# The squared-ReLU MLP as seven block products instead of eight, with its activations staged through DRAM

**Trace summary.** The page is one execution under the profiler, slowest core; times in us unless marked ns, Lnnn a source line. Parts: engine busy times, 40 slices in busy tenths (PEclk is TensorE's granted clock), DMA queues, the critical chain, the costliest instruction groups (busy, mean ns, idle before and its releaser), DMA issues. The chain is left out here.

```text
span 2759.5 us, 53612 instructions
## 1 busy us (share of the span) xinstructions
PE 2627.3 (95%) x22262; PEld 2436.0 (88%) x22262; DVE 1286.0 (47%) x2218; ACT 865.5 (31%) x1636; POOL 706.2 (26%) x564
## 2 busy tenths in 40 slices
PE   8999999999978996999989999999999999999998
PEld 8999999998967784666668999988999999999998
DVE  6989989413134445556543452244333323324233
ACT  5323111112223333677743122144221121120232
POOL 2222212223144331222115225201522211222241
PEclk9999999999969797999999999999999999999999
DMA  5122363322286646445235441152111111111111
GB/s 190 47 70 55 101 108 93 92 88 84 73 277 214 219 132 211 135 151 181 93 137 185 132 168 47 62 194 97 46 39 46 47 46 46 47 46 46 47 54 64
DMA packets 149348, 290.38 MB, mean 105 GB/s; under 512 B 28356, under 2 KB 97160, under 8 KB 146354
## 3 DMA queue, kind: packets, MB, share of 16 engines
q1 hardware_dynamic: 137586, 255.49, 29.4%
q0 software_dynamic: 11520, 31.47, 3.6%
HBM read 245.94 MB, written 51.93 MB: 108 GB/s over the span
## 5 line engine op out<-in xcount | busy, mean ns | idle before, releaser
L147 POOL TENSOR_TENSOR mlp_w_low<-mlp_w_raw,mlp_w_high 128x1024 fp32r<-128x1024 f32 x66 | 159.2, 2412 | 614.5 <-ACT mlp_w_high L143 614.5
L147 POOL TENSOR_TENSOR in_w_low<-in_w_raw,in_w_high 128x1024 fp32r<-128x1024 f32 x59 | 147.1, 2494 | 545.5 <-ACT in_w_high L143 545.5
L373 PE MATMUL in_psum<-x_high,in_w_high 128*128 128x352 f32 x1416 | 266.5, 330 | 21.1 <-DVE x_low L568 11.1
L2917 PE MATMUL mlp_psum<-mlp_in,mlp_w_high 128*128 128x352 f32 x1536 | 264.9, 324 | 0.0
L373 PEld LDWEIGHTS in_psum<-x_high,in_w_high 128*128 128x128 f32 x1416 | 237.2, 191 | 29.2 <-issue 14.8
L373 PE MATMUL in_psum<-x_low,in_w_high 128*128 128x352 f32 x1416 | 259.9, 325 | 0.0
L373 PE MATMUL in_psum<-x_high,in_w_low 128*128 128x352 f32 x1416 | 258.6, 324 | 0.0
L143 ACT ACTIVATE mlp_w_high<-mlp_w_raw 128x1024 fp32r<-128x1024 f32 x66 | 70.0, 1061 | 589.3 <-PE mlp_psum L2917 589.3
L2917 PEld LDWEIGHTS mlp_psum<-mlp_in,mlp_w_high 128*128 128x128 f32 x1536 | 251.2, 189 | 0.2
L373 PEld LDWEIGHTS in_psum<-x_low,in_w_high 128*128 128x128 f32 x1416 | 235.9, 190 | 0.0
L373 PEld LDWEIGHTS in_psum<-x_high,in_w_low 128*128 128x128 f32 x1416 | 234.4, 189 | 0.0
(11 more groups left out here) (514 smaller groups left out, 4803.1 us busy)
## 6 DMA issues: line engine op xcount, KB each, us to landing
mlp_w_raw<-in_w_mlp SPq DMA_DIRECT2D x64, 512.0 KB, 3.5
in_w_raw<-in_w_in SPq DMA_DIRECT2D x59, 512.0 KB, 4.2
gdnp_page_ring<-in_cache_cmp POOLq DMA_DIRECT2D x128, 128.0 KB, 4.9
gdnp_page_ring<-in_cache_cmp SPq DMA_DIRECT2D x128, 128.0 KB, 5.4
u_scratch<-stage SPq DMA_DIRECT2D x28, 528.0 KB, 5.2
aux<-u_scratch SPq DMA_DIRECT2D x24, 528.0 KB, 4.1
nsa_ring<-in_cache_slc SPq DMA_DIRECT2D x90, 128.0 KB, 4.0
nsa_ring<-in_cache_slc POOLq DMA_DIRECT2D x70, 128.0 KB
```

The costliest lines, as they stand in the source:

```text
L147: self.nc.gpsimd.tensor_tensor(self.low[:, i % 2, 0:k * P], self.raw[:, i % 2, 0:k * P], self.high[:, i % 2, 0:k * P].bitcast(F32), ALU.su ...
L373: return mm(psum[:, e % 2, n, 0:WN], w[:, i % 2, c * P:(c + 1) * P], a[:, c, n * WN:(n + 1) * WN], start=x == 0 and c == 0, stop=x == 2 an ...
L2917: return mm(psum[:, e % 2, n, 0:WN], w[:, i % 2, c * P:(c + 1) * P], a(c)[:, column(n)], start=x == 0 and c == 0, stop=x == 2 and c == CHU ...
```

**Starting point.**

| | before |
|---|---|
| time, median of three | 2766.21 us |
| time of the profiled execution | 2761.14 us |
| its span | 2759.5 us |
| TensorE busy | 2627.3 us, 95% |
| VectorE busy | 1286.0 us, 47% |
| ScalarE busy | 865.5 us, 31% |
| GpSimd busy | 706.2 us, 26% |
| mean granted TensorE clock | 0.969 |
| DMA | 290.38 MB, 105 GB/s |

**Task.**

```python
def sq_relu_mlp(h, w1, w2):
    return jnp.square(jax.nn.relu(h @ w1)) @ w2
...
        xp = xp + sq_relu_mlp(rmsnorm(xp, norm_mlp[l]), w_ff1[l], w_ff2[l])
...
        xs = xs + sq_relu_mlp(rmsnorm(xs, norm_mlp[l]), w_ff1[l], w_ff2[l])
    y_prompt = rmsnorm(xp, norm_final)
    y_sample = rmsnorm(xs, norm_final)
```

**Modification.** The activations of the MLP become a 2 x 2 block matrix: two halves of the channels by two halves of the columns (528). So do a pair of weight tiles: two tiles of 128 output channels, 16 tiles apart, by two halves of the contracted channels. Sums and differences of the blocks (Winograd's form of Strassen's algorithm) give each pair by seven block products. One such product, a unit, has 3 x 4 x 2 = 24 matmuls of 264 columns. There are 16 pairs for the up product and 16 for the down product, so 32 x 7 = 224 units with 5,376 matmuls, where there were 64 tiles with 4,608 matmuls of 352 columns.

GpSimd makes four sums of weight blocks for each pair and the rest of seven rounded blocks. VectorE puts the seven products of a pair together, applies the ReLU and a factor for each token (now ahead of the square), and makes the four sums of hidden blocks that the down product needs. All up pairs come first; their seven hidden blocks per pair go to a new DRAM tensor of 4 x 7 x 4 tiles of 128 x 528. The down product has four groups of four pairs. Ahead of each group its 28 tiles are loaded again into the halves of the operand tiles that the units before them have left, ScalarE rounds them, and VectorE makes their rests. At the start the seven operands of the up product are made from `x` by ScalarE and VectorE. The final norm's sums go through PSUM at the end for two column halves, and the result is scaled in four blocks behind them.

```diff
+def output_and_mlp(nc, t, o, ones, ident, gains, x, ring, first, second_space, low_end, hidden):
+
+    PRODUCTS, UP_PAIRS, PAIRS = 7, 16, 32
+    B11, B21, T2, T1, T3, B22, T4 = range(PRODUCTS)
+    HW, CW, KH, LOOK = W // 2, W // 4, CHUNKS // 2, 3
+    OUT_ORDER = [h * KH + c for c in range(KH) for h in range(2)]
...
+    STEPS_DOWN = ["x11", "x11_end", "u2", "x12_u", "x12", "x22", "u3", "x22_end", "x21_u", "x12_end", "x21_end"]
...
+    sequence = [("unit", u) for u in range(PRODUCTS * PAIRS)]
+    sequence[4:6] = [("rows", 0), ("unit", 4), ("spread", 0), ("unit", 5), ("spread", 1)]
...
         @block.sync
         def _(sp):
+            def load_pair(p):
+                if p < PAIRS:
+                    for tile in range(2):
+                        if p >= 2:
+                            sp.wait_ge(*((a_split, PRODUCTS * (p - 1)) if tile else (s_made, 4 * (p - 1))))
+                        elif p == 1 and tile == 0:
+                            sp.wait_ge(ring.split, CHUNKS)
+                        sp.dma_start(raw(p, tile), t["w_mlp"][2 * p + tile]).then_inc(a_in[2 * (p % 2) + tile], 16)
+
+            def store(p, k, src, name):
+                if name in SQUARED:
+                    sp.wait_ge(hidden_squared, 4 * p + SQUARED.index(name) + 1)
+                else:
+                    sp.wait_ge(up_step, at_step(p, name))
+                sp.dma_start(hidden[p // 4, k, p % 4], src).then_inc(stored[k], 16)
+
+            def load_b(p, k):
+                if p >= UP_PAIRS - 1 and p % 4 == 3 and p < PAIRS - 1:
+                    g = (p + 1 - UP_PAIRS) // 4
+                    sp.wait_ge(unit_done, PRODUCTS * p + k + 1)
+                    sp.wait_ge(stored[k], 16 * 4 * (g + 1))
+                    for c in range(KH):
+                        sp.dma_start(b_raw(k, c), hidden[g, k, c]).then_inc(b_in[k], 16)
+
             for i in range(2, 4):
...
+            for p in range(PAIRS):
+                for k in range(PRODUCTS):
+                    if p < UP_PAIRS:
+                        if k == 1:
+                            store(p, B11, h11, "h11")
+                        if k == 4:
+                            store(p, B22, h22, "h22")
+                        if k == 6:
+                            for which, src, name in ((T1, t1, "t1"), (T3, t3, "t3"), (T2, t2, "t2"), (B21, h21, "h21"), (T4, t4, "t4")):
+                                store(p, which, src, name)
+                    load_b(p, k)
...
+            def make_s(p, i):
+                a11, a12 = raw(p, 0)[:, 0:KH * P], raw(p, 0)[:, KH * P:D]
+                a21, a22 = raw(p, 1)[:, 0:KH * P], raw(p, 1)[:, KH * P:D]
+                if i == 0:
+                    pool.wait_ge(a_in[2 * (p % 2) + 1], 16 * (p // 2 + 1))
+                    if p:
+                        pool.wait_ge(a_split, PRODUCTS * (p - 1) + 5)
+                    G.tensor_tensor(s_space[:, :], a21, a22, ALU.add).then_inc(s_made, 1)
+                elif i == 1:
+                    pool.wait_ge(s_made, 4 * p + 1)
+                    if p:
+                        pool.wait_ge(a_split, PRODUCTS * (p - 1) + 6)
+                    G.tensor_tensor(s_late[:, :], s_space[:, :], a11, ALU.subtract).then_inc(s_made, 1)
+                elif i == 2:
+                    pool.wait_ge(a_split, PRODUCTS * p + 4)
+                    G.tensor_tensor(s_space[:, :], a11, a21, ALU.subtract).then_inc(s_made, 1)
+                else:
+                    pool.wait_ge(s_made, 4 * p + 2)
+                    G.tensor_tensor(s_late[:, :], a12, s_late[:, :], ALU.subtract).then_inc(s_made, 1)
+
+            def rest(u):
+                if u >= PRODUCTS * PAIRS:
+                    return
+                p, k = divmod(u, PRODUCTS)
+                pool.wait_ge(a_rounded, u + 1)
+                G.tensor_tensor(a_low(u), a_source(p, k), a_high(u).bitcast(F32), ALU.subtract).then_inc(a_split, 1)
+                for i in {0: (0, 1), 3: (2, 3)}.get(k, ()):
+                    make_s(p, i)
+
...
+                if p >= LAST_GROUP:
+                    for (b, n), after in final_after.items():
+                        if after == k:
...
+            def unit(u):
+                p, k = divmod(u, PRODUCTS)
+                pe.wait_ge(a_rounded, u + 1)
+                for wait in bank_free("unit", u):
+                    pe.wait_ge(*wait)
+                operands = lambda x_, c: ((a_low if x_ == 2 else a_high)(u)[:, c * P:(c + 1) * P], (b_low if x_ == 1 else b_high)(k, c))
+
+                def one(x_, c, n, start, stop):
+                    a, b = operands(x_, c)
+                    return mm(sums_of(u)[:, n, :], a, b[:, n * CW:(n + 1) * CW], start=start, stop=stop)
+
+                if p == 0:
+                    for c in range(KH):
+                        pe.wait_ge(in_split, in_number[k, c])
+                        for x_ in range(3):
+                            if c == 0 and x_ == 2:
+                                pe.wait_ge(a_split, u + 1)
+                            for n in range(2):
+                                end = one(x_, c, n, x_ == 0 and c == 0, x_ == 2 and c == KH - 1)
+                else:
+                    if p >= UP_PAIRS and p % 4 == 0:
+                        pe.wait_ge(b_split, KH * (PRODUCTS * ((p - UP_PAIRS) // 4) + k + 1))
+                    for n in range(2):
+                        for x_ in range(3):
+                            if n == 0 and x_ == 2:
+                                pe.wait_ge(a_split, u + 1)
+                            for c in range(KH):
+                                end = one(x_, c, n, x_ == 0 and c == 0, x_ == 2 and c == KH - 1)
+                end.then_inc(unit_done, 1)
...
+            for kind, i in sequence:
+                if kind == "unit":
+                    unit(i)
+                    continue
+                for wait in bank_free(kind, i):
...
+            def high(u):
+                if u >= PRODUCTS * PAIRS:
+                    return
+                p, k = divmod(u, PRODUCTS)
+                if k in (2, 3, 4, 5):
+                    act.wait_ge(s_made, 4 * p + {2: 2, 3: 1, 4: 3, 5: 4}[k])
+                else:
+                    act.wait_ge(a_in[2 * (p % 2) + (k == 6)], 16 * (p // 2 + 1))
+                if u >= 4:
+                    act.wait_ge(unit_done, u - 3)
+                act.activation(a_high(u), a_source(p, k), ACT.Copy).then_inc(a_rounded, 1)
...
+            def high_of_b(u):
+                if u < 0:
+                    return
+                p, k = divmod(u, PRODUCTS)
+                if p >= UP_PAIRS - 1 and p % 4 == 3 and p < PAIRS - 1:
+                    act.wait_ge(b_in[k], 16 * KH * ((p + 1 - UP_PAIRS) // 4 + 1))
+                    for c in range(KH):
+                        act.activation(b_high(k, c), b_raw(k, c), ACT.Copy).then_inc(b_rounded, 1)
...
+            def hidden_step(p, name):
+                unit = PRODUCTS * p
+                plus = lambda to, a, b: V.tensor_tensor(to, a, b, ALU.add).then_inc(up_step, 1)
+                minus = lambda to, a, b: V.tensor_tensor(to, a, b, ALU.subtract).then_inc(up_step, 1)
+                if name == "h11_sum":
+                    dve.wait_ge(unit_done, unit + 2)
+                    dve.wait_ge(copied, 2 * p + 1)
+                    if p:
+                        dve.wait_ge(stored[B11], 16 * p)
+                    plus(in_halves(h11), in_halves(partial), sums_of(unit + 1))
+                elif name == "u2":
+                    dve.wait_ge(unit_done, unit + 3)
+                    if p == 0:
+                        dve.wait_ge(copied, 1)
+                    plus(in_halves(h12), in_halves(partial), sums_of(unit + 2))
+                elif name == "u3":
+                    dve.wait_ge(unit_done, unit + 5)
+                    dve.wait_ge(up_step, at_step(p, "u2"))
+                    if p:
+                        dve.wait_ge(stored[B21], 16 * p)
+                    plus(in_halves(h21), in_halves(h12), sums_of(unit + 4))
+                elif name == "u4":
+                    dve.wait_ge(copied, 2 * p + 2)
+                    dve.wait_ge(up_step, at_step(p, "u3"))
+                    plus(h12, h12, h22)
+                elif name == "h22_sum":
+                    dve.wait_ge(up_step, at_step(p, "u4"))
+                    plus(h22, h22, h21)
+                elif name == "h12_sum":
+                    dve.wait_ge(unit_done, unit + 6)
+                    plus(in_halves(h12), in_halves(h12), sums_of(unit + 5))
+                elif name == "h21_sum":
+                    dve.wait_ge(unit_done, unit + 7)
+                    plus(in_halves(h21), in_halves(h21), sums_of(unit + 6))
+                elif name[4:] == "relu":
+                    h, n = {"h11": (h11, 0), "h22": (h22, 1), "h12": (h12, 1), "h21": (h21, 0)}[name[:3]]
+                    dve.wait_ge(up_step, at_step(p, name[:3] + "_sum"))
+                    if p == 0:
+                        dve.wait_ge(total_ready, n + 1)
```

(164 more changed lines are left out.)

486 lines of the change are left out of this document (294 added, 192 removed).

**After the run.** New time over old: 1.0076, so slower.

The change makes the kernel slower: 2783.43 us (median of four runs, 2782.2 to 2783.99) against 2764.56 us for the kernel before beside it. The ratio is 1.0076, with a 95% interval of 1.0064 to 1.0088, so the loss is 18.9 us. The profiled executions differ by 2781.2 - 2759.5 = 21.7 us of span.

A forecast was written before the change was run, and what follows sets the result against it. The prediction took TensorE to bound the kernel where the change acts. Its terms, 68 - 12 - 12 - 8 - 4 = 32 us gained, gave 2734 us, with a range of 2690 to 2785 us.

The forecast's parts named there:

- TensorE bounds the kernel, and the shorter matmuls save 68 us: MLP products: removing 4,608 matmuls at 0.163 us (751 us) and adding 5,376 at 0.127 us (683 us) gains 68 us.
- The splits ahead of each down group cost some 8 us over all: Down product: VectorE's 28 splits of reloaded hidden tiles ahead of each down group cost some 8 us over all.
- The prediction's own way to the other side: Exclusion sets the pace: 25 us per up pair, 10 us per reload, 2813 us; slower by over 0.2% had chance 0.20.
- The up pairs lose 0.5 to 1 us each: 16 up pairs: 22.2 us of mutually exclusive VectorE and GpSimd work against 21.3 us per pair loses some 12 us.
- Preparing the operands delays the first pair by 12 us: Start of the up product: preparing the first operands delays the first pair by about 12 us.
- The last norm costs 4 us more: End of the kernel: the larger last norm costs 4 us.

**Why the prediction was wrong.**

The forecast was 2734 us, faster, with a chance of 0.20 for slower; the kernel became slower by 18.9 us, to 2783.43 us. The main cause is that the down product's operands come back from DRAM unsplit, at four reloads, and VectorE has to split 28 tiles (subtract the rounded tile from the whole one) in about the time of one pair of weight tiles, while GpSimd's operations shut it out of SBUF (four splits took 2.56 us with GpSimd still, and 6.28 us beside it). The second half of the products loses 61 us against its matmuls, 40.9 us of it TensorE waiting for these splits. With the splits cut to 8 columns the kernel took 2729.61 us, 52.7 us less than the changed kernel and 33.8 us less than the kernel before. With GpSimd's operations cut to 8 columns around the four reloads, and the splits whole, it took 2746.68 us, 35.6 us less than the changed kernel. So some two thirds of what the splits cost is the exclusion (30 of 50 us within the stage), and part of the rest is still exclusion, where GpSimd's full operations begin again under the last splits of a reload. It is not the way through DRAM: with the splits short and all 112 transfers in place, 0.2 us of waiting for splits was left.

Step by step:

- *TensorE bounds the kernel, and the shorter matmuls save 68 us.* The saving is right in kind, and sized too low. A matmul of 264 columns took 0.122 us, not 0.127 us, and one of 352 took 0.1613 us, not 0.163 us; the products save 87 us. The prediction gave a shorter matmul a fixed part on the word of one stretch of sixteen. In a row of 2,592 matmuls without a wait the cost is 0.756 of the longer one's, and the columns are 0.75. But TensorE did not bound the kernel at the reloads.
- *The splits ahead of each down group cost some 8 us over all.* This is the step that failed. The sixteen down pairs lose 61 us, all of it around the four reloads. The prediction put the exclusion into the up pairs, with a sum over a whole pair, and gave the reload one small number without doing the same sum. It would have been: 28 splits and 11 adds at 0.70 us are 27.3 us for VectorE in a pair of 20.5 us. That alone the splits' lead over TensorE nearly holds, as the kernel with GpSimd cut shows: there a unit's four splits and one add took 3.1 us, against 2.9 us of matmuls. But 11 x 1.25 us of GpSimd that exclude it make up to 41 us; it is a bound, since seven of the eleven adds read PSUM, and such adds were not held. The second reload took VectorE 38.1 us, from 2459.40 to 2497.50 us. The prediction's own way to the other side named 10 us at each of four reloads; they lost about 15 us each. The other half of that way, 25 us for each up pair, did not come.
- *The up pairs lose 0.5 to 1 us each.* The size is right: one comes every 21.45 us where its matmuls need 20.5 us, 13 us over fifteen pairs. The reason is right only in part, so there is some luck in the size. The prediction added up the exclusive work of VectorE and GpSimd over a whole pair, 22.2 us, but both have room in it: VectorE is busy for 14.0 and GpSimd for 15.6 of 21.4 us. TensorE's wait is one for GpSimd's rest of one block, 0.6 us in a pair, at the end of a chain of sum, rounding and rest. Ahead of the matmuls at 2142.93 us the first sum of that chain took 1.73 us beside VectorE's ReLU, and the sum behind it 1.28 us, so 0.45 us of the 0.57 us would be the exclusion. With GpSimd cut to 8 columns in all pairs but the first, the other edits in place too, 2,592 matmuls ran without a wait; no run separates the length of the chain from the exclusion in it. VectorE's ReLU took 0.71 us without contention, not 1.11 us: the 2,226 ns at 1,056 columns that the estimate rested on was taken beside a GpSimd operation of 2.41 us, so it was stretched already.
- *Preparing the operands delays the first pair by 12 us.* Too low: it lost 28 us, and 10.7 us of that was a wait of another kind, for a square root that stood in ScalarE's queue behind roundings of operands not yet made. With the root alone moved ahead of them, the kernel took 2770.52 us, 11.8 us better than the change and still above the kernel before; the first pair took some 10 us less.
- *The last norm costs 4 us more.* Too low: 12.5 us. Nothing of the scaling runs beside matmuls any longer, and three blocks of 3.8 us stand behind each other on VectorE.
- *The clock was not in the prediction.* A wait can be paid twice. Behind waits of 3.66, 4.02 and 4.30 us units of 24 matmuls took 4.69, 5.26 and 4.50 us, at mean granted clocks of 0.64, 0.55 and 0.67, and not 3.16 us. It is no rule for each wait: behind another one of 3.65 us, at 2578.78 us, a unit took 3.16 us at 1.00, and behind one of only 2.58 us, at 2673.04 us, the clock was 0.50 at first. The stage's mean clock was 0.96, and TensorE was busy for 690 us where 5,376 matmuls at 0.122 us and the norms' few need some 661 us. So about 29 us of the loss, spread over the parts above, are not idle time. They are matmuls that took longer, and the filling of TensorE behind each wait, since a unit by itself took 3.16 us at the full clock where 24 x 0.122 us are 2.9 us; the two were not told apart.

**What to carry to other kernels.**

A saving on the bounding engine has to be set against the work that it gives to the others in each stage by itself, and above all in the stage with the most of it: here over the whole stage VectorE stood idle for a third of the time, and in the 34 us of a reload for none of it. Where VectorE and GpSimd both read pairs of SBUF operands, their times add up, as the four splits that took 2.56 us alone and 6.28 us beside GpSimd show; count them as one engine. In an in-order queue an operation that is ready has to stand ahead of one that waits: moving one square root forward was worth about 10 us.

**What the runs showed of the hardware.**

VectorE's adds with one operand in PSUM were not held by GpSimd: 80 of them took 689 to 706 ns, while the add of two SBUF operands in the same pairs averaged 1,298 ns. In long rows at the full granted clock a float32r matmul's cost went with its columns, 0.122 us for 264 (2,592 in 316.00 us) and 0.1613 us for 352 (992 in 160 us), which leaves some 4 ns for a fixed part; the estimate from a run of sixteen was 4% high.
